# Rotary embedding of a fused decoder layer: rotation matmul replaced by a half-swap copy, with the multiplies on two engines

### What does this kernel compute?

```python
def partial_rope(t, pos):
    half = ROT_DIM // 2                      # ROT_DIM = 32
    ...
    cos = jnp.concatenate([jnp.cos(ang), jnp.cos(ang)], axis=-1)[None, :, None, :]
    sin = jnp.concatenate([jnp.sin(ang), jnp.sin(ang)], axis=-1)[None, :, None, :]
    tr = t[..., :ROT_DIM].astype(jnp.float32)
    rot_half = jnp.concatenate([-tr[..., half:], tr[..., :half]], axis=-1)
    tr = (tr * cos + rot_half * sin).astype(t.dtype)
    return jnp.concatenate([tr, t[..., ROT_DIM:]], axis=-1)
...
q = rms_norm(q.reshape(shp), q_norm_gain)
k = rms_norm(k.reshape(shp), k_norm_gain)
for g, (window, dilation) in enumerate(DILATED_GROUPS):    # (128,1), (512,4), (2048,16)
    qg = partial_rope(q[:, :, g], pos)
    kg = partial_rope(k[:, :, g], pos)
    o_g, lse_g = dilated_window_attention(qg, kg, v[:, :, g], window, dilation)
```

### What does the change do?

The rope is taken out of the entry per group and done once per k or q tile of a unit, in pieces of 1024 to 1536 tokens (the widest k in three pieces). The halves are swapped by two copies from SBUF to SBUF on the SP queue, into a bf16 tile; the sign lies in the sine table. Pool multiplies the tile by the cosine in place, VectorE multiplies the swapped copy by the sine and adds. Four empty entries are put ahead of each unit's attention in `bg_q`.

```diff
-            rtmp = [sbb(f"rtmp{i}", [32, 512], F32) for i in range(2)]
-            B_rtmp = [Buf("rtmp0"), Buf("rtmp1")]
+            rotb = sbb("rotb", [32, 1536], BF16)
+            B_rot = [Buf("rot0"), Buf("rot1")]
@@ post_qk
-                def stage_c():
-                    S.op("pe", lambda t: t.matmul(prot[0:32, 0:n], lhsT=rt, rhs=dst32, start=True, stop=True),
-                         reads=[BD, B_mskb], writes=[B_prot])
-                    ti = nxt("rtmp", 2)
-                    S.op("dve", lambda v: v.tensor_tensor(
-                        out=view3(rtmp[ti][:, 0:n], r), in0=view3(prot[0:32, 0:n], r), in1=gd["sin"], op=ALU.mult),
-                        reads=[B_prot, B_tab], writes=[B_rtmp[ti]])
-                    tj = nxt("rtmp", 2)
-                    S.op("dve", lambda v: v.tensor_tensor(
-                        out=view3(rtmp[tj][:, 0:n], r), in0=dst32, in1=gd["cos"], op=ALU.mult),
-                        reads=[BD, B_tab], writes=[B_rtmp[tj]])
-                    S.op("dve", lambda v: v.tensor_tensor(
-                        out=dst32, in0=view3(rtmp[ti][:, 0:n], r), in1=view3(rtmp[tj][:, 0:n], r), op=ALU.add),
-                        reads=[B_rtmp[ti], B_rtmp[tj]], writes=[BD])
-
                 stage_b.res = (("pp", i), ("sq", si))
                 own_q.append(stage_b)
-                own_q.append(stage_c)
@@ new function
+            def queue_rope(kind, g, u):
+                st = kS[u] if kind == "k" else qS[u]
+                BD = B_kS[u] if kind == "k" else B_qS[u]
+                if kind == "q":
+                    chunks = [(0, 1024, 2048, 3072, (1, 4, 16)[g])]
+                elif g == 0:
+                    chunks = [(0, 1152, 1920, 3072, 1)]
+                elif g == 1:
+                    chunks = [(0, 1536, 1536, 3072, 4)]
+                else:
+                    chunks = [(0, 1024, 0, 2048, 16, 0), (1024, 2048, 0, 2048, 16, 1), (2048, 3072, 2048, 3072, 16)]
+                for ch in chunks:
+                    def stage_r(ch=ch):
+                        c0, c1, t0, t1, r = ch[:5]
+                        n = c1 - c0
...
+                        S.op("sp", lambda s_: s_.dma_start(out=rotb[0:16, 0:n], in_=st[16:32, c0:c1]),
+                             reads=[BD], writes=[B_rot[0]], dsem="drot0")
+                        S.op("sp", lambda s_: s_.dma_start(out=rotb[16:32, 0:n], in_=st[0:16, c0:c1]),
+                             reads=[BD], writes=[B_rot[1]], dsem="drot1")
+                        S.op("pool", lambda g_: g_.tensor_tensor(out=dv, in0=dv, in1=tv(0), op=ALU.mult),
+                             reads=[BD, B_tab], writes=[BD])
+                        S.op("dve", lambda v: v.tensor_tensor(out=rv, in0=rv, in1=tv(1), op=ALU.mult),
+                             reads=[B_rot[0], B_rot[1], B_tab], writes=[B_rot[0], B_rot[1]])
+                        S.op("dve", lambda v: v.tensor_tensor(out=dv, in0=dv, in1=rv, op=ALU.add),
+                             reads=[BD, B_rot[0], B_rot[1]], writes=[BD])
+                    own_q.append(stage_r)
@@ attention
-                order = [pre, mk_s(0), mk_s(1), mk_p(0), mk_s(2), mk_p(1), mk_s(3), mk_p(2), mk_p(3)]
+                def mk_nop():
+                    def nop():
+                        pass
+                    return nop
+                order = [mk_nop() for _ in range(4)] + [pre, mk_s(0), mk_s(1), mk_p(0), mk_s(2), mk_p(1), mk_s(3),
+                                                        mk_p(2), mk_p(3)]
@@ loop over heads, groups and kinds, behind the projections of one kind
+                        if kind != "v":
+                            queue_rope(kind, g, u)
@@ _host_consts
-    tab[0:16, 1] = np.sin(ang)
+    tab[0:16, 1] = -np.sin(ang)
```

More of the change, by code:

```diff
@@ L179, in build_program @@
                     + [f"do{i}" for i in range(3)] + [f"dc{i}" for i in range(5)] + [f"db{i}" for i in range(4)]
-                    + [f"dwo{i}" for i in range(2)] + [f"dr{i}" for i in range(3)])
+                    + [f"dwo{i}" for i in range(2)] + [f"dr{i}" for i in range(3)] + ["drot0", "drot1"])
         sems = {k: es.enter_context(nc.semaphore("s_" + k)) for k in semnames}
@@ L556, in post_v, with tv @@
                             own_q.append(stage_t)
+            def queue_rope(kind, g, u):
[13 more added lines that the diff above has]
+                        n = c1 - c0
+                        flat = st[0:32, c0:c1]
+                        dv = flat if r == 1 else flat.rearrange("p (r l) -> p r l", r=(8 if len(ch) == 6 else r))
+                        rb = rotb[:, 0:n]
+                        rv = rb if r == 1 else rb.rearrange("p (r l) -> p r l", r=(8 if len(ch) == 6 else r))
+                        def tv(cs):
+                            a_ = tab[:, cs, t0:t1]
+                            if r > 1:
+                                a_ = a_.rearrange("p (l r) -> p r l", r=r)
+                            if len(ch) == 6:
+                                a_ = a_[:, 8 * ch[5]:8 * ch[5] + 8, :]
+                            return a_
+                        S.op("sp", lambda s_: s_.dma_start(out=rotb[0:16, 0:n], in_=st[16:32, c0:c1]),
[9 more added lines that the diff above has]
+                    own_q.append(stage_r)
```

### What does the profiler show before the change?

How to read it: one execution, slowest core, us unless ns; L and a number is a source line. 1 busy time by engine, 2 the same in 40 slices (tenths; PEclk the granted TensorE clock), 3 DMA queues, 4 the chain that set the end, 5 groups by cost and what they waited for, 6 DMA issues and landing times. The chain is left out here.

```text
span 2154.4 us, 25363 instructions; the slowest of 8 cores (2129.6 to 2154.4 us)
## 1 busy us (share of the span) xinstructions
PE 1752.4 (81%) x9192; PEld 797.2 (37%) x9192; DVE 852.1 (40%) x1146; ACT 576.3 (27%) x987; POOL 189.5 (9%) x178
## 2 busy tenths in 40 slices
PE   2327888888897897887888888888289999999898
PEld 1323333333343333333333333333134444444343
DVE  4533544444454454364363453454145221211111
ACT  4642323323323323333332332332111111111000
POOL 0000000000000000000000000000211121212000
PEclk9999998998998999999998998999599999999999
DMA  6555334324414414423333423433797979788785
GB/s 214 204 109 45 30 30 39 31 21 39 40 15 35 47 13 40 40 20 34 36 30 30 40 20 30 40 30 30 68 82 67 91 71 83 71 77 78 127 188 164
DMA packets 336554, 134.55 MB, mean 62 GB/s; under 512 B 315664, under 2 KB 324880, under 8 KB 333200
## 3 DMA queue, kind: packets, MB, share of 16 engines
q0 software_dynamic: 323328, 89.01, 44.7%
q1 hardware_dynamic: 8496, 35.53, 4.8%
q10 hardware_dynamic: 4608, 8.39, 1.4%
HBM read 213.52 MB, written 8.39 MB: 103 GB/s over the span
## 5 line engine op out<-in xcount | busy, mean ns | idle before, releaser
L250 PE MATMUL bp_pp<-s_hTo,s_wr 128*128 128x512 bf16 x2560 | 647.1, 400 | 0.0
L250 PE MATMUL bp_pp<-s_hTh,s_wr 128*128 128x512 bf16 (+2 forms) x1664 | 359.4, 355 | 51.9 <-DMA s_wr<-w_in 51.9
L250 PE MATMUL cp_cpp<-s_hTo,s_wr 128*128 128x512 bf16 x1536 | 341.7, 382 | 24.3 <-DMA s_wr<-w_in 20.8
L250 PEld LDWEIGHTS bp_pp<-s_hTo,s_wr 128*128 128x128 bf16 x2560 | 247.6, 102 | 286.3 <-issue 59.2
L205 POOL DMA_DIRECT2D s_wr<-w_in x136 | 155.4, 1143 | 1485.7 <-PE bp_pp L250 744.7
L250 PEld LDWEIGHTS cp_cpp<-s_hTo,s_wr 128*128 128x128 bf16 x1536 | 150.8, 98 | 209.9 <-issue 32.5
L250 PEld LDWEIGHTS bp_pp<-s_hTh,s_wr 128*128 128x128 bf16 x1664 | 140.8, 101 | 188.9 <-issue 87.0
L502 DVE TENSOR_TENSOR b_rtmp<-bp_prot,b_tab 32x512 f32<-32x512 f32 (+1 forms) x144 | 119.1, 827 | 101.1 <-PE bp_prot L499 99.9
L481 ACT ACTIVATE b_sq<-bp_pp 128x512 bf16<-128x512 f32 (+1 forms) x144 | 83.2, 578 | 236.3 <-PE bp_pp L250 234.3
L488 ACT ACTIVATE b_rr<-bp_pS 128x512 f32<-128x512 f32 (+1 forms) x144 | 83.4, 579 | 169.0 <-PE bp_pS L485 168.2
L313 PE MATMUL tpa<-s_mskb,a_xn 128*128 128x128 bf16 x384 | 44.8, 309 | 98.6 <-DVE a_xn L303 98.6
(11 more groups left out here) (81 smaller groups left out, 1374.7 us busy)
## 6 DMA issues: line engine op xcount, KB each, us to landing
s_wr<-w_in POOLq DMA_DIRECT2D x136, 512.0 KB, 9.1
a_xt<-xh SPq DMA_DIRECT2D x24, 1024.0 KB, 4.9
c_wo<-w_out POOLq DMA_DIRECT2D x4, 2048.0 KB, 30.5
c_xr<-xh ACTq DMA_DIRECT2D x32, 256.0 KB, 4.7
out<-c_ob SPq DMA_DIRECT2D x32, 256.0 KB, 4.1
c_wb<-w_ba POOLq DMA_DIRECT2D x16, 256.0 KB, 4.5
c_wb<-w_bp POOLq DMA_DIRECT2D x16, 256.0 KB, 9.2
a_gb<-gain SPq DMA_DIRECT2D x1, 1024.0 KB, 9.5
```

What stands on the lines that cost most here:

```text
L250: S.op("pe", lambda t, i=i, kc=kc, mov=mov, wt=wt, n=n: t.matmul(pp[i][:, 0:n], lhsT=wt[:, kc, :], rhs=mov(kc), start=(kc == 0), stop=(kc ...
```

### What were the times without the change?

| | |
|---|---|
| time, median of 2 runs | 2209.82 us (2162.55 to 2257.09) |
| profiled execution | 2156.44 us, span of the slowest core 2154.4 us, cores 2129.6 to 2154.4 us |
| PE busy | 1752.4 us (81%) |
| DVE / ACT / POOL busy | 852.1 us (40%) / 576.3 us (27%) / 189.5 us (9%) |
| TensorE clock granted, core 7 | 0.936 of full |
| weight load `s_wr<-w_in` | 136 loads, 512 KB each, 9.1 us median from issue to landing |
| rope on VectorE: L502 | 144 times, 119.1 us |

### What was predicted before the run?

TensorE was taken as the bound of the attention stage, weights streaming behind. Up to 150 us saved against 136 us of weight stalls gave -14 us from the profiled 2156 us; predicted 2145 us, range 2070 to 2240 us.

### Did it help?

Slower: a run takes 7.8% more time than it did.

| | before | changed |
|---|---|---|
| median | 2173.95 us (2157.44 to 2257.09, 10 runs) | 2344.15 us (2337.28 to 2487.07, 12 runs) |
| ratio to before | | 1.078, 95% interval 1.0735 to 1.0826 |
| profiled execution, span | 2156.44 us, 2154.4 us | 2339.07 us, 2337.5 us |
| PE busy / rest of the span | 1752.4 / 402.0 us | 1710.6 / 626.9 us |
| granted clock, slowest core | 0.936 | 0.904 |

What follows compares the result with a forecast made beforehand.

Steps and rivals of the forecast that it cites:

- weight loads would stand behind Pool's multiply: Pool's in-order queue: next block's load waits behind the last rope; four TensorE stalls per head, 17 us, 136 us in all.
- the worst: TensorE's weight stall behind the three serial chunks of the widest k, put at 6 us per head.
- The block that the prediction worked out: Block starting at 683.1 us: load lands near 700.5 us, block ends near 697 us, TensorE stalls about 3.5 us.
- the length of the rope chain: Copies, Pool multiply, VectorE multiply and add, off TensorE: their length by itself would not matter; no cost given.
- Pool's multiply costs about 2.5 us: Cosine multiply on Pool, estimated at 2.5 us after 2.5 us for the copy, setting when the next load starts.
- The expected gain: Attention stage: rotation matmuls, their waits and a shorter VectorE queue together save up to 150 us.
- The rotation waits: TensorE's waits to start the 144 small rotation matmuls for q and k would vanish, about 101 us.
- a shorter VectorE queue: Half the elementwise work moved off VectorE shortens the queue behind score waits and similar ones, perhaps 20 us.
- The way to a slower kernel: Copies and Pool multiplies about 2 us longer each add 8 us and more per head, ending at 2230 us.

Runs made afterwards that it cites:

- the fastest kernel: Changed kernel with weight loads issued two blocks earlier and Pool's cosine product in its own tile: 2057.55 us, 0.956 of the kernel before.

### Why was the prediction wrong?

The prediction said 2145 us (2070 to 2240): a gain of up to 150 us from the vanished rotation matmuls, their waits and work off VectorE, and 136 us of new stalls for weights, which nearly cancel. The kernel took 2344.15 us, 7.8% more than before.

**The main cause of the measured outcome** is the cosine multiply on Pool as the change places it: it writes in place over the data that the two copies read, so it starts only when they have landed, together with VectorE's sine multiply, and what stands behind it in Pool's queue and behind its result in VectorE's waits for it. With this multiply alone moved to VectorE the loss was gone (2155.52 us, ratio 1.000). With it left on Pool but given its own output tile, so that it starts with the copies, the ratio was 0.988 instead of 1.078; a control with its own tile but the late start kept (and weight loads issued early in both) went back from 0.956 to 1.043. How much of this is the late start and how much the collision with VectorE, no run separates.

**That weight loads would stand behind Pool's multiply: right in mechanism, half of the loss.** The prediction counted four late loads per head. TensorE's waits for weights went from 7 to 39, which is four per head. It sized three at 3.5 us and the worst at 6 us, 17 us per head, 136 us in all; measured were 266.2 us more (51.9 to 318.1 us), 8.3 us for each. In one head the four were 1.6, 4.0, 15.2 and 13.1 us. The block that the prediction worked out (the load of a head's first q) cost less than it said: 1.6 us, not 3.5. It had the block before that q end near 697 us, while the trace before shows its ring buffer free only at 698.50 us. The two longest carry the error. Behind the three pieces of the widest k, sized at 6 us, TensorE stood 15.2 us: each piece takes 8 us from copy to add, with 4.4 us for Pool's multiply and not the estimated 2.5. At the first k of the next head it stood 13.1 us; in the kernel without the four empty entries, which keep attention out of the short block before it, no stall stands there. When only the loads were issued two blocks earlier, the wait for weights fell to 45.2 us, but the time only to 2239.86 us (1.039).

**That the length of the rope chain "would not matter by itself": this step failed.** With the loads out of the way the kernel was still 3.9% slower than before. VectorE issues its add behind Pool's product and takes its instructions in order; it stood 161.4 us waiting for Pool in the changed kernel, and v copies, masks and normalisations stood behind it. TensorE then waited for those: with early loads 81.7 us for the rope of q before the scores, 75.6 us for copies of transposed v, 44.0 us for masks. With Pool started early as well VectorE's wait for Pool was nil, these three waits fell to 42.3, 16.8 and 18.9 us, and the time by 182 us. The prediction took Pool as an engine beside the path; it was on the path of VectorE.

**That Pool's multiply costs about 2.5 us: this held only while VectorE does not do the same.** For the same shapes the multiply took, alone (own tile) and released together with VectorE's sine multiply (in place), where VectorE started first:

| tile (table stride) | Pool alone | Pool beside VectorE | VectorE's sine multiply |
|---|---|---|---|
| q, 1024 tokens (1) | 2.11 us | 2.61 us | 0.68 us |
| k, 1152 tokens (1) | 2.35 us | 2.91 us | 0.75 us |
| q, 1024 tokens (4) | 2.13 us | 3.17 us | 1.22 us |
| q or k, 1024 tokens (16) | 2.6 us | 4.4 us | 2.0 us |
| k, 1536 tokens (4) | 3.1 us | 4.7 us | 1.75 us |

Pool loses 0.5 to 1.8 us, three quarters and more of the time for which VectorE's multiply runs, and VectorE loses nothing. But this goes by who starts first. In 63 of the 64 pairs of the changed kernel VectorE started 0.04 to 0.05 us ahead of Pool. In the one pair in which Pool was ahead, by 0.02 us, Pool took its 2.35 us and VectorE 2.94 us instead of 0.75:

```profile
184.31 2.35 POOL L573 TENSOR_TENSOR b_kS<-b_kS,b_tab 32x1152 bf16<-32x1152 bf16 x1 [34.50 <-DMA b_rotb<-b_kS]
184.33 2.94 DVE L575 TENSOR_TENSOR b_rotb<-b_rotb,b_tab 32x1152 bf16<-32x1152 bf16 x1 [3.25 <-DMA b_rotb<-b_kS]
...
378.74 0.74 DVE L575 TENSOR_TENSOR b_rotb<-b_rotb,b_tab 32x1152 bf16<-32x1152 bf16 x1 [2.73 <-DMA b_rotb<-b_kS]
378.79 2.92 POOL L573 TENSOR_TENSOR b_kS<-b_kS,b_tab 32x1152 bf16<-32x1152 bf16 x1 [31.05 <-DMA b_rotb<-b_kS]
```

The same pair stands in the kernels with early loads and with Pool held behind the copies. So of two such multiplies the later one makes hardly any progress until the first has ended. The Trainium skill, in "SBUF — State Buffer", section "Who interferes with whom", says that a VectorE instruction with two SBUF inputs contends with a GpSimd instruction that reads SBUF. By that rule both multiplies of a rope collide when one event releases both, and this case's traces agree: for the widest k Pool took 4372 ns when released together and 2619 ns when started apart.

**The expected gain was real and was given back.** The rotation waits (98.6 us; the prediction had 101) are gone, and TensorE's busy time fell by 41.8 us, by 71 us where the clock stayed near that of before (33 us were predicted). Of the 20 us hoped for from a shorter VectorE queue, the wait of the scores for the rope of q fell from 22.7 to 6.4 us. But the removed rope entry had also kept neighbouring normalisations apart, as it seems: the wait for the squares rose from 26.3 to 83.7 us. An empty entry in its place took 57 us from the kernel with the cosine on VectorE (1.000 to 0.977) and 63 us from the one with early loads. Which of the waits carries this was not settled, since the wait for the squares fell only from 91.3 to 64.5 us in the latter. The prediction put this cost at nothing without a reason. Whether the empty entry would help the fastest kernel too was not run.

**The way to a slower kernel** that the prediction named was copies and multiplies 2 us longer each time, 8 us and more per head, ending at 2230 us (8 us per head give 2209). The copies were as estimated (2.6 us from the first issue to VectorE's start in the timeline), the multiply of the widest k was 1.9 us longer, and the time was 114 us beyond even that: the wait in VectorE's queue, the wait for the squares and a lower clock were not in it.

TensorE's clock went the same way: between 300 and 1300 us the granted clock was 0.92 before, 0.87 in the changed kernel, 0.91 with early loads, and 0.96 with early loads and the own tile. More standing still went with a lower granted clock, and so each stall cost more than its length. Of the 184 us of span between the last two kernels 127 us are less standing still; the other 57 us are the same matmuls (8885 recorded in both), busy 1704.2 us at a mean granted clock of 0.923 and 1647.0 us at 0.960. The prediction had no term for this.

### What carries over to other kernels?

An operation moved to an idle engine still joins that engine's in-order queue: look at what stands behind it there (here the weight loads) and at who takes its result in order (here VectorE's add, 161 us), and issue loads ahead of work that waits. Before VectorE and Pool are given halves of one elementwise job, see whether one event releases both; a separate output tile let Pool start with the copies, some 3 us earlier, and was worth 9 points of time by itself. What was left of the chain, 266.5 us in which VectorE stood for the two copies in the fastest kernel, was not worked on: VectorE could be given other work there. When an entry of an interleaving list vanishes, its place may have carried the spacing of the others: put an empty one there once to see.

### What did the runs show of the hardware?

- Pool's and VectorE's two-input multiplies held each other up when they overlapped, and the one that started later paid. With its own tile, Pool's 24 multiplies of the widest k took 62.9 us alone and 104.9 us when released with VectorE's, which started first. Where Pool started 0.02 us ahead, VectorE took 2.94 us instead of 0.75. In the changed kernel with the own tile alone VectorE began its eight 1536-token multiplies about 0.5 us before Pool's ended (0.7 us once), and they took 2.08 to 2.32 us instead of 1.75.
- In every row of the table Pool's loss is the overlap of the two less some 0.13 us: for 1152 tokens both ran for 0.70 us and Pool lost 0.56, for the widest k it was 1.95 and 1.8 us.
- The stride of the table made VectorE's bf16 multiply of 32x1024 go from 0.68 us (stride 1) to 1.22 us (4) and 2.00 us (16), Pool's alone only from 2.11 to 2.13 and 2.6 us. The Trainium skill, in "VectorE: DVE Perf Modes", section "Mode 2×_1P — pack two bf16 into one 32-bit read", describes the packed reading of bf16 pairs, which asks for a step of one; the step from 0.68 to 1.22 us fits it, the further one to 2.00 us is not told there.
- The small copies from SBUF to SBUF (32 KB by the profile's count) landed after 1.9 us in the changed kernel, where no weight load was in flight with them; with early loads, where one is under way at every q, those of q landed after 4.3 to 4.7 us (medians). Sixteen of the 40 pairs of copies for k met no load there either and kept their time. That part of the chain got longer while the kernel got faster.
